# A hybrid attention step: own values and a table load ahead of four row conversions, gated heads turned one row sooner, three gate rows in split products

## The edit

Three things change. The last three of the eight `gr` rows become a section of split rows `gs` (the same weights at the same place in the stream): ScalarE converts them before `x_rows_hi`, VectorE before `x_rows_lo`, and TensorE adds three products of each. On ScalarE the load of the table for logs and exponentials and the copy of the own values `v_own` come before the conversions of `wb`, which are spread: two rows after `v_own`, one after the sparse values, one after the head norms; on VectorE the `wb` rows follow in the same manner, behind `s_in` and `s_mid`. TensorE turns the gated heads before row 3 of `wb` instead of after it, and one row of `wa`, not two, is converted before the turned heads are read.

```diff
@@ constants
-               ("gr", 8 * KD), ...
+               ("gr", 5 * KD), ("gs", 3 * KD), ...
+ROW_ENDS[ROW0["gs"] + 2] = "gr1"
@@ ScalarE
             act.wait_ge(sem("krem_ready"), GH)
+            hi("gs", 0, 3)
             act.wait_ge(sem("x_rows_loaded"), 16)
...
             for n in HEAD_ORDER:
                 turned(n)
-            hi("wb", 0, 4)
             logs_and_exps()
             for q in range(2):
                 filled(act, f"gv{q}")
                 nc.scalar.activation(v_own[...], ps[...gv{q}...], ACT.Copy)
+            hi("wb", 0, 2)
             for g in range(KVH):
                 attended(g)
+            hi("wb", 2, 3)
...
-            hi("wa", 0, 2)
+            hi("wb", 3, 4)
+            hi("wa", 0, 1)
             for q in range(2):
                 filled(act, f"gt{q}")
                 nc.scalar.activation(gla_hi[:, 4 * q:4 * q + 4, :], blocks(f"gt{q}"), ACT.Copy)
-            hi("wa", 2, KD)
+            hi("wa", 1, KD)
@@ VectorE
             tt(gk[:, :, :], gk[:, :, :], e_left[:, :, :], ALU.mult)
+            lo("gs", 0, 3)
             for j in range(GT):   # x_rows_lo
...
             lo("gv", 0, KD)
-            lo("wb", 0, 4)
             # s_in (2 instructions), s_mid (4 instructions)
+            lo("wb", 0, 2)
             for g in range(KVH):
                 attended_lo(g)
+            lo("wb", 2, 3)
             # gla: the norm and the gate
-            lo("wa", 0, 2)
+            lo("wb", 3, 4)
+            lo("wa", 0, 1)
             # gla_lo
-            lo("wa", 2, 4)
+            lo("wa", 1, 4)
@@ TensorE
-            whole("gr", own)
+            output_gates()      # rows 0 to 4 as before, then:
+                pe.wait_ge(sem("xn_lo_made"), 1)
+                for k in range(5, KD):
+                    r = ROW0["gs"] + k - 5
+                    pe.wait_ge(sem("hi_made"), r + 1)
+                    for q in range(2):
+                        w = row_hi[:, r % HI_SLOTS, 512 * q:512 * q + 512]
+                        pe.matmul(bank(f"gr{q}"), xn_hi[:, k, :], w, start=False, stop=False)
+                        pe.matmul(bank(f"gr{q}"), xn_lo[:, k, :], w, start=False, stop=False)
+                    lo_made(pe, r)
+                    for q in range(2):
+                        w = panels_lo[slot][:, c.start + 512 * q:c.start + 512 * q + 512]
+                        ins = pe.matmul(bank(f"gr{q}"), xn_hi[:, k, :], w, start=False, stop=(k == KD - 1))
...
-            split("wb", dsa_hi, dsa_lo)
-            for q in range(2):
-                emptied_by(pe, f"o{q}", 2)
-                turn_blocks("gt", gla[...], q, 4)
+            def turn_gated(k):
+                if k == 3:
+                    for q in range(2):
+                        emptied_by(pe, f"o{q}", 2)
+                        turn_blocks("gt", gla[...], q, 4)
+
+            split("wb", dsa_hi, dsa_lo, wait=turn_gated)
```

More of the change, by code:

```diff
@@ L60 @@
 UNIT_COUNTS = [("il", KD), ("iq", 2 * KD), ("gk", GH * KD), ("ak", KD), ("av", KD), ("aq", 4 * KD), ("gq", GH * KD),
-               ("gr", 8 * KD), ("ga", 8 * KD), ("gb", 8 * KD), ("gv", 8 * KD), ("wb", 8 * 4), ("wa", 8 * KD), ("out", 8 * KD),
+               ("gr", 5 * KD), ("gs", 3 * KD), ("ga", 8 * KD), ("gb", 8 * KD), ("gv", 8 * KD), ("wb", 8 * 4), ("wa", 8 * KD), ("out", 8 * KD),
                ("up", 2 * KF * KD), ("down", KD * KF)]
@@ L81 @@
 ROW = 8
-SECTIONS = [(name, dict(UNIT_COUNTS)[name] // ROW) for name in ("gk", "ak", "av", "ga", "gb", "gv", "wb", "wa", "out", "down")]
+SECTIONS = [(name, dict(UNIT_COUNTS)[name] // ROW) for name in ("gk", "ak", "av", "gs", "ga", "gb", "gv", "wb", "wa", "out", "down")]
 ROW0 = {name: sum(c for _, c in SECTIONS[:i]) for i, (name, _) in enumerate(SECTIONS)}
@@ L1100, in split, with output_gates @@
                             ins.then_inc(sem("row_used"), 1)
-            def whole(name, x):
+            def output_gates():
                 for q in range(2):
-                    open_bank(f"{name}{q}")
-                for k in range(KD):
-                    u_ = UNIT0[name] + ROW * k
+                    open_bank(f"gr{q}")
+                for k in range(5):
+                    u_ = UNIT0["gr"] + ROW * k
                     for q in range(2):
-                        ins = pe.matmul(bank(f"{name}{q}"), x(k), unit(u_ + 4 * q, n=4), start=(k == 0), stop=(k == KD - 1))
+                        ins = pe.matmul(bank(f"gr{q}"), own(k), unit(u_ + 4 * q, n=4), start=(k == 0), stop=False)
+                    last_use(u_ + ROW - 1, ins)
+                pe.wait_ge(sem("xn_lo_made"), 1)
+                for k in range(5, KD):
+                    r = ROW0["gs"] + k - 5
+                    slot, c = row_slot(r)
+                    pe.wait_ge(sem("hi_made"), r + 1)
[7 more added lines that the diff above has]
+                        ins = pe.matmul(bank(f"gr{q}"), xn_hi[:, k, :], w, start=False, stop=(k == KD - 1))
                         if k == KD - 1:
-                            close_bank(f"{name}{q}", ins)
-                    last_use(u_ + ROW - 1, ins, closes=(k == KD - 1))
+                            close_bank(f"gr{q}", ins)
+                    if k < KD - 1:
+                        ins.then_inc(sem("row_used"), 1)
             def turn_blocks(name, rows, q, n):
@@ L1309, in _ @@
                 emptied_by(pe, f"pv{g}", 2)
-            split("wb", dsa_hi, dsa_lo)
-            for q in range(2):
-                emptied_by(pe, f"o{q}", 2)
-                turn_blocks("gt", gla[:, :, :].rearrange("t h v -> t (h v)"), q, 4)
+            def turn_gated(k):
+                if k == 3:
+                    for q in range(2):
+                        emptied_by(pe, f"o{q}", 2)
+                        turn_blocks("gt", gla[:, :, :].rearrange("t h v -> t (h v)"), q, 4)
+            split("wb", dsa_hi, dsa_lo, wait=turn_gated)
             def turn_merged(q):
```

## What the kernel has to compute

```python
xn = rmsnorm(x, attn_pre_norm)
h = xn @ w_in          # split into g_q, g_k, g_v, g_low, g_r, a_q, a_k, a_v, i_q, i_k, i_w, gate_logits
log_a = log_sigmoid(g_low @ w_gla_gate_up + b_gla_gate) / TAU
gla_o, gla_s = gla_recurrence(g_q, g_k, g_v, log_a, gla_s0)      # linear recurrence, 4 heads of 128 x 256
gla_o = rmsnorm_per_head(gla_o, gla_head_norm) * silu(g_r)       # g_r: 1024 output gates
dsa_o = sparse_attend(...)                                       # 8 heads, keys by an indexer's top-k
gate_a, gate_b = split(sigmoid(gate_logits))
mixed = (gate_a * (gla_o @ w_branch_gla) + gate_b * (dsa_o @ w_branch_dsa)) @ w_out
x = x + rmsnorm(mixed, attn_post_norm)
# then rmsnorm, w_up (1024 x 5632), a causal conv of width 3, gelu, w_down (2816 x 1024), rmsnorm, residual
```

## Where the time went without the edit

| what | value |
|---|---|
| median of 3 runs | 345.42 us (344.32 to 347.62) |
| the profiled execution | 345.25 us, span 343.5 us on the slowest core (cores 337.2 to 343.5) |
| TensorE busy | 323.3 us (94%) |
| VectorE busy | 239.1 us (70%) |
| ScalarE busy | 173.1 us (50%) |
| chain that ended last | PE 73%, DMA 10%, DVE 9%, ACT 5% |
| weight panels | 68 loads of 1024 KB, median 8.0 us from issue to landing |

### One profiled run, no edit

The page is one execution under the profiler, slowest core; times in us unless marked ns, Lnnn a source line. Parts: engine busy times, 40 slices in busy tenths (PEclk is TensorE's granted clock), DMA queues, the critical chain, the costliest instruction groups (busy, mean ns, idle before and its releaser), DMA issues.

```text
span 343.5 us, 4808 instructions; the slowest of 8 cores (337.2 to 343.5 us)
## 1 busy us (share of the span) xinstructions
PE 323.3 (94%) x1850; PEld 264.7 (77%) x1850; DVE 239.1 (70%) x415; ACT 173.1 (50%) x288; POOL 15.8 (5%) x44
## 2 busy tenths in 40 slices
PE   6799999999999999999997898899999999999993
PEld 5747587789647678669984676589999999997882
DVE  2279899999927888668117698745555565589983
ACT  2079410913515884576276675353324333568942
POOL 1030000000100000000001000000001000030000
PEclk9696999899999999999999999999999999999997
DMA  6999913037996006997739678678999999989901
GB/s 156 302 324 327 338 56 124 1 122 248 291 321 244 0 0 210 293 324 277 235 115 323 208 257 253 266 253 276 337 341 332 343 335 358 328 285 324 347 10 61
DMA packets 14167, 81.97 MB, mean 239 GB/s; under 512 B 1616, under 2 KB 2912, under 8 KB 5312
## 3 DMA queue, kind: packets, MB, share of 16 engines
q1 hardware_dynamic: 12512, 75.20, 66.1%
q0 software_dynamic: 1488, 6.45, 5.4%
q10 hardware_dynamic: 144, 0.01, 0.0%
HBM read 79.86 MB, written 1.79 MB: 238 GB/s over the span
## 4 chain that ended last, share of the span: by engine, by line
PE 73%; DMA 10%; DVE 9%; ACT 5%; issue 1%; SPq 1%; DVEq 0%; ACTq 0%
PE ps L1035 27%; DMA xg<-x_keys_t 5%; PE ps L1075 5%; DMA slot<-weights 5%; PE ps L1070 5%; PE ps L1071 4%; PE ps L1049 4%; PE ps L1109 4%; DVE slot_lo L649 4%; PE ps L1051 4%; PE ps L1055 3%; PE ps L1271 3%; PE ps L1277 3%; ACT row_hi L412 2%; PE ps L1168 1%
## 5 line engine op out<-in xcount | busy, mean ns | idle before, releaser
L649 DVE TENSOR_TENSOR slot_lo<-slot,row_hi 128x1024 fp32r<-128x1024 f32 x72 | 84.6, 1219 | 25.1 <-ACT row_hi L412 25.0
L412 ACT ACTIVATE row_hi<-slot 128x1024 fp32r<-128x1024 f32 x72 | 72.1, 1053 | 18.4 <-DMA slot<-weights 15.3
L1035 PE MATMUL ps<-x1t,slot 128*128 128x128 f32 x704 | 79.0, 275 | 0.0
L1035 PEld LDWEIGHTS ps<-x1t,slot 128*128 128x128 f32 x704 | 78.8, 192 | 0.1
L618 ACT ACTIVATE hc<-hbuf,small_sb 128x128 f32<-128x128 f32 x44 | 18.2, 484 | 22.9 <-DVE hbuf L967 22.9
L1049 PE MATMUL ps<-xg_hi,row_hi 128*128 128x512 f32 x48 | 21.7, 453 | 0.0
L977 DVE SCALAR_TENSOR_TENSOR hc<-hbuf,small_sb,hc 128x128 f32<-128x128 f32 x44 | 12.5, 345 | 12.8 <-ACT hc L618 12.8
L1051 PE MATMUL ps<-xg_lo,row_hi 128*128 128x512 f32 x48 | 21.3, 445 | 0.0
L1035 PEld LDWEIGHTS ps<-xn,slot 128*128 128x128 f32 x160 | 18.6, 196 | 0.1
L1035 PE MATMUL ps<-xn,slot 128*128 128x128 f32 x160 | 18.6, 279 | 0.0
L649 DVE TENSOR_TENSOR hbuf<-ps,root_row 128x512 f32<-128x512 f32 x11 | 7.6, 691 | 11.4 <-PE ps L1035 11.4
(11 more groups left out here) (261 smaller groups left out, 573.1 us busy)
## 6 DMA issues: line engine op xcount, KB each, us to landing
slot<-weights SPq DMA_DIRECT2D x68, 1024.0 KB, 8.0
xg<-x_keys_t SPq DMA_DIRECT2D x4, 512.0 KB, 16.1
x_rows_sb<-x_rows POOLq DMA_DIRECT2D x1, 1536.0 KB, 20.0
gains_sb<-gains POOLq DMA_DIRECT2D x2, 512.0 KB, 8.0
cache_sb<-cache POOLq DMA_DIRECT2D x1, 768.0 KB, 12.6
small_sb<-small SPq DMA_DIRECT2D x1, 730.5 KB, 18.6
xg<-x_own_t SPq DMA_DIRECT2D x2, 256.0 KB, 4.6
s_in<-state POOLq DMA_DIRECT2D x1, 512.0 KB, 5.2
```

Of the source, the lines that this page charges most:

```text
L412: nc.scalar.activation(row_hi[:, r % HI_SLOTS, :], panels[slot][:, c], ACT.Copy).then_inc(sem("hi_made"), 1)
L649: return nc.vector.tensor_tensor(out, a, b, op)
L1035: ins = pe.matmul(ps[:, BANK[name], w * c:w * c + w], unit(un), x(i), start=(i == 0), stop=(i == k - 1))
```

## Measured

Slower: a run takes 0.59% more time than it did.

The kernel with the change takes 347.37 us (median of 20 runs) against 345.47 us (20 runs) before: a ratio of 1.0059, 95% interval 1.0037 to 1.0080, so about 2.0 us slower. Some executions run with one or both dies at a lower granted clock, and the ratios leave them out; in the first four experiments nearly all did, the kernel before included, so for those no ratio is given and only cores with a mean clock of 0.96 or more are compared.

The account below looks back on a forecast made before the run. TensorE's order was taken to bound the kernel, though where the change acts it waits for the other two engines. 345.4 us less 2.8 (2.5 branch stage, 0.3 gates) gave 342.6 us, range 339.8 to 345.8.

Parts of the forecast that it names:

- the branch stage: From sparse values to `wa` and on: `wa` starts 3.6 to 4.0 us sooner, of which 2.5 us reach the end.
- the output gates: Three of eight gate rows split: most of the gain is lost to a late panel, 0.3 us counted.
- the idle time before the recurrence outputs and before `wa`: TensorE's waits in the branch stage, 1.80 us for `s_mid` and 1.62 us for `gla_lo`, were to go.
- VectorE's conversions: Before and after the merge: three `wa` rows, not two, then six rows taking 6.89 us, moving by only about 2.1 us.
- the landing: Last gate row's panel, asked for near 90.9 us, lands near 97 to 98 us, leaving ScalarE's later work no sooner.
- ScalarE's 3.40 us of idle time: ScalarE's idle time before `x_rows_hi`, where three gate-row conversions of about 1.05 us each were put.
- The way to a slower time: Last gate row's panel lands at 101 us, ScalarE holds tanh and turned keys back 3.7 us; kernel takes 346.6 us.
- 1.05 us of TensorE time: At the output gates, three split rows at 1.37 us instead of 1.72 us each save TensorE 1.05 us.

Follow-up runs that it names:

- the first four experiments: Against the kernel before: branch stage alone; output gates alone (349.53 us). Against the changed kernel: prompt rows converted first; eight products of ones added. No ratios given.

## Afterwards

### Why the prediction was wrong

The forecast was 342.6 us, 2.8 us faster: 2.5 us from the branch stage and 0.3 us from the output gates. The measured time was 347.37 us, slower by a ratio of 1.0059 (1.0037 to 1.0080), about 2.0 us.

**Main cause: the split output gates cost more than the branch stage gains, by the place of their conversions on ScalarE.** ScalarE was given three gate-row conversions, whose two weight panels were still on their way, ahead of the three prompt-row conversions, which wait for no panel. The stretch from the first gate product to the first prompt-sum product went from 18.3 us on every core to 21.1 us in the mean and 23.0 us at worst. With only that order reversed, on ScalarE and in the same way on VectorE, and all products the same, it took 19.2 us, and the kernel ran at a ratio of 0.9934 to the kernel before (0.9885 to 0.9983) instead of 1.0059. The Trainium skill, TensorE: Matmul & The Clock Gate, table at the head, calls ScalarE's queue strict FIFO. The trace agrees: on one core the prompt rows could have been converted from 91.6 us on, and they start at 102.97 us, right behind the last gate row's conversion.

**The branch stage: right in mechanism, and nearly in size.** It was said that the idle time before the recurrence outputs and before `wa` goes, that `wa` then starts 3.6 to 4.0 us sooner, that VectorE's conversions take part of it back and move up by only 2.1 us, and that 2.5 us reach the end. Measured: `wa` 3.24 us sooner, somewhat less than forecast, VectorE's run 2.1 us sooner, 0.8 us given back before `out`, 2.4 us left, all of it still there at the up and down stages. With the branch stage changed alone the kernel ran at 0.9934 (0.9881 to 0.9986), about 2.3 us faster.

**The output gates: the step that failed is the landing, and with it the claim that ScalarE's 3.40 us of idle time hold the conversions.** Two things went wrong.

- The prediction let the last gate row's panel land "near 97 to 98 us", 7.8 to 8.8 us after the first gate product. Its own numbers, 90.9 us plus the median landing of 8.0 us, make 98.9 us, or 9.7 us after. Measured on the eight cores: 8.2 to 11.3 us after, mean 10.3 us. From the landing to the first prompt-sum product the chain on ScalarE, VectorE and TensorE takes 10.1 us on the four cores whose clock stayed up, so there the stretch is landing plus 10.1: 8.2 gives 18.2, 10.6 gives 20.6, 10.8 gives 20.9 and 11.3 gives 21.4 us. Everything beyond 8.2 us is loss, so even the median landing would have given +1.5 us, not -0.3 us.
- The idle 3.40 us came before the panels had landed. On six cores ScalarE waited for the panel of the first gate row too; on one, about 7.3 us of a 10.23 us stretch of idle time were that panel's. An idle stretch is free only for work whose inputs are there.

The trace of the kernel before had the answer. The same panel, asked for at the same point, landed there 8.0 us after the first gate product on one core and 10.1 to 11.3 us after on the other seven, which cost nothing, because TensorE alone used it, in the last of its eight gate rows, about 12.0 us after (seven rows of 1.72 us). The way to a slower time was seen in kind: the prediction's worst case, a landing near 101 us that makes ScalarE hold tanh and the turned keys back by 3.7 us, was taken for a tail, and it was the landing that the slowest core already showed (11.3 us after its first gate product at 89.2 us). The stretch grew by 2.8 us in the mean and by 4.7 us on the worst core, the clock's part, told next, included.

**What was missing: the clock.** While it waits for the turned keys, TensorE is idle for 2.2 us on seven of eight cores, and on four of these its granted clock then falls from 1.00 to 0.50, the 1.2 GHz level, for 6.8 to 6.9 us (3.4 us on one of them). With eight products of ones put into that wait, none of six cores fell, and the stretch after the wait was back at 21.4 us from 22.4 to 22.8 us. On three of the four cores the lower clock also lengthened the way from the landing to the first prompt-sum product, from 10.1 to 11.9 us; on the worst core 1.8 of the 4.7 us are the clock's. The Trainium skill, TensorE: Matmul & The Clock Gate, Part 1, What's actually happening, says that the default state is throttled and that activity releases it. These traces agree: the clock fell in or after the idle stretch and came back with TensorE at work.

**What stays open: why the time grew by more than the mean.** Summed up, the average core lost only 0.86 us from the gates to the down stage, and the kernel took about 2.0 us longer. A stretch that was equal on all cores now follows each core's own panel landings, and the longest way from the gates to the down stage grew by 1.97 us, from 218.18 to 220.15 us. It is likely that this spread makes up the rest, but it isn't shown: in the profiled execution another core ended last, one with a way of 216.9 us and a late start of its gates, and the slowest span grew by only 1.5 us, from 343.5 to 345.0 us.

**Is the gate split worth having at all?** Its 1.05 us of TensorE time never reached the end. With the prompt rows converted first the stretch still took 19.2 us against 18.3 us with unsplit gates, and the whole change in that order and the branch stage alone have the same ratio, 0.9934. Where the panels land early and TensorE arrives late there may be something in it; no run here showed a gain.

### What to carry to other kernels

Before putting work into an engine's idle stretch, ask when each of its inputs arrives, and order an engine's program by when inputs are there: a conversion that waits for a load belongs behind work that doesn't, unless another engine needs it first, as on three cores of the kernel with the prompt rows first, where TensorE waited for the gate rows and the stretch took 20.2 us. Take a load's landing from the same load in the trace and not from the median of all, then find the landing at which the chain behind it begins to cost; if the median lies beyond that, the loss is the likely case and not the tail. In a kernel timed by its slowest core, a wait that varies from core to core can cost more than its mean, and a short wait of TensorE can cost the clock as well.

### What the runs showed of the hardware

- Two products of 128x128 by 128x512 in full float32 take 1.72 us; the same two in six split products take 1.36 to 1.40 us. The split saves a fifth of TensorE's time and costs 1.05 us of ScalarE and 1.22 us of VectorE for each row.
- An idle stretch of 2.2 us was followed by half the granted clock on TensorE on four of seven cores in one execution of the changed kernel, and not on the other three (core 2 fell, core 4 with the same 2.2 us did not). With only the output gates split, it was four of eight cores after 2.0 to 2.2 us.
- The same 1024 KB load, asked for 1.9 us after the first gate product on every core, landed 6.3 to 9.4 us later on the eight cores of one execution.
- A switch of ScalarE's table cost 1.28 us here and nothing beside it: the instruction before ended at 105.91 us, the load ran from 105.93 us, and tanh started at 107.23 us. The Trainium skill, ScalarE: Activation LUTs, What ACT_TABLE_LOAD costs, gives 1283 ns and a drain of about 1380 ns on top. The first figure agrees, the drain does not appear, and the measurement decides.
